# A hybrid RWKV-7 and attention backbone: first inversion placed between the last pairs, two projection tiles moved one stage on, and the recurrence's first loads issued a stage earlier

**Profile.** One profiled execution on the slowest core, in us unless ns is written; L12 is line 12 of the kernel. 1 busy time (PEld: TensorE's weight loads), 2 busy tenths in 40 slices (PEclk: granted clock), 3 DMA queues, 4 the chain that ended last, 5 costly groups with the idle time before them and its releaser, 6 DMA issues. The chain is left out here.

```text
span 2665.2 us, 30601 instructions
## 1 busy us (share of the span) xinstructions
PE 2264.6 (85%) x12110; PEld 1197.5 (45%) x12110; DVE 885.6 (33%) x1800; ACT 439.2 (16%) x800; POOL 230.9 (9%) x442
## 2 busy tenths in 40 slices
PE   5699999898956844668798999998869989999987
PEld 1244444344324512556586444443358854444433
DVE  2014444587834971335402011122131020211112
ACT  2122222222100122322102111110020031111100
POOL 1002222223210000112000000000000000000000
PEclk9699999999968977667799999999989999999999
DMA  9688999996647804350741899999943429999996
GB/s 353 267 319 317 362 368 369 363 357 231 240 191 289 336 31 196 120 193 2 309 150 56 344 421 421 421 421 421 422 168 109 144 110 401 421 421 421 421 421 253
DMA packets 128649, 771.73 MB, mean 290 GB/s; under 512 B 33041, under 2 KB 39169, under 8 KB 43025
## 3 DMA queue, kind: packets, MB, share of 16 engines
q1 hardware_dynamic: 97216, 718.09, 66.6%
q0 software_dynamic: 8448, 41.22, 4.2%
q10 hardware_dynamic: 22864, 10.73, 1.6%
HBM read 727.18 MB, written 42.80 MB: 289 GB/s over the span
## 5 line engine op out<-in xcount | busy, mean ns | idle before, releaser
L1847 PE MATMUL p_gu<-ring,hg 128*64 128x512 f32 x2048 | 455.5, 601 | 24.3 <-DMA ring<-in_experts 22.9
L460 PE MATMUL p_in<-hT,wring 128*128 128x512 f32 (+1 forms) x960 | 381.9, 545 | 5.5 <-DVE rkv L762 2.6
L1847 PEld LDWEIGHTS p_gu<-ring,hg 128*64 128x64 f32 x2048 | 148.9, 138 | 308.5 <-issue 306.3
L460 PEld LDWEIGHTS p_in<-hT,wring 128*128 128x128 f32 x960 | 178.4, 193 | 216.7 <-issue 203.4
L1868 PE MATMUL p_d<-ring,uT 128*64 128x512 f32 x1024 | 228.3, 595 | 4.6 <-DMA ring<-in_experts 2.4
L427 PE MATMUL p_mod<-mring,scol 128*32 128x512 f32 x1280 | 182.6, 655 | 50.5 <-DMA mring<-in_mod_w 26.8
L2036 DVE TENSOR_TENSOR act_g<-act_g,p_gu 64x512 f32<-64x512 f32 x32 | 22.1, 692 | 529.0 <-ACT act_g L1939 529.0
L1883 PE MATMUL p_x<-comb,mixT 128*128 128x256 f32 x512 | 127.6, 392 | 12.1 <-DVE x L2023 5.8
L1868 PEld LDWEIGHTS p_d<-ring,uT 128*64 128x64 f32 x1024 | 71.4, 137 | 144.7 <-issue 130.7
L2031 DVE COPY mixT<-p_d 64x1024 f32<-64x1024 f32 x32 | 39.3, 1227 | 268.3 <-PE p_d L1868 268.3
L1825 PE MATMUL p_x<-mixT,htok 128*128 128x256 f32 x512 | 117.2, 389 | 5.8 <-DVE mixT L2013 5.8
(11 more groups left out here) (306 smaller groups left out, 2351.9 us busy)
## 6 DMA issues: line engine op xcount, KB each, us to landing
ring<-in_experts SPq DMA_DIRECT2D x384, 1024.0 KB, 19.6
mring<-in_mod_w SPq DMA_DIRECT2D x192, 1024.0 KB, 7.8
wring<-in_w_in SPq DMA_DIRECT2D x38, 1024.0 KB, 8.5
scratch_rec<-rec POOLq DMA_DIRECT2D x8, 3848.0 KB, 14.1
rec_rc<-scratch_rec SPq DMA_DIRECT2D x8, 3592.0 KB, 16.2
ring<-in_w_out SPq DMA_DIRECT2D x16, 1024.0 KB, 20.8
ring<-in_f_out SPq DMA_DIRECT2D x16, 1024.0 KB, 19.6
scratch_tri<-rec POOLq DMA_DIRECT2D x128, 32.0 KB, 2.3
```

Of the source, the lines that this page charges most:

```text
L460: mm = pe.matmul(p_in[:, bank, 0:cols.stop - cols.start], wring[:, slot, k * P:(k + 1) * P], hT[:, k, cols], start=k == 0, stop=k == KT - 1)
L1847: mm = pe.matmul(p_gu[side * C:side * C + C, j % 2, :], hg[:, (j // 4) % 2, k, (j % 4) * CAP:(j % 4 + 1) * CAP], w[side][:, kk * NB:(kk + ...
```

**Old kernel.**

| what | value |
|---|---|
| median of 3 runs | 2664.34 us (2663.22 to 2665.37) |
| the profiled execution's own time | 2666.82 us |
| its span | 2665.2 us |
| mean granted TensorE clock | 0.917 |
| busy: TensorE, VectorE, ScalarE, GpSimd | 2264.6, 885.6, 439.2, 230.9 us |

**Task.**

```python
m_lat = (s_lat @ mod_w[l] + mod_b[l])[:, None, :]
...
p_ctx = h_ctx @ w_in
p_lat = h_lat @ w_in
pa_c = centred_shift(p_ctx[..., :A_COLS], mu_prev, mu_next)
...
def wkv7_scan(s0, r, w, k, v, a, b, reverse):
    def step(s, inp):
        r_t, w_t, k_t, v_t, a_t, b_t = inp
        sa = jnp.einsum('bhij,bhj->bhi', s, a_t)
        s = s * w_t[:, :, None, :] + sa[..., None] * b_t[:, :, None, :] + v_t[..., None] * k_t[:, :, None, :]
        return s, jnp.einsum('bhij,bhj->bhi', s, r_t)
...
for d, rev in enumerate((False, True)):
    s_c, y_c = wkv7_scan(s0, rc, dec_c, k_c, vc, -kkc, kkc * a_c, rev)
    _, y_l = wkv7_scan(s_c, rl, dec_l, k_l, vl, -kkl, kkl * a_l, rev)
    ys_l.append(y_l)
...
k_all = jnp.concatenate([kc, kl], axis=1)
v_all = jnp.concatenate([vc_b, vl_b], axis=1)
p = jax.nn.softmax(q @ k_all * scale)
out_lat = jnp.concatenate([ya_l, p @ v_all], axis=-1) @ w_out
```

**Change tried.** Of the four attention tiles that the input stage projected (keys and values of all 512 tokens), the two of the values move to the attention stage, with their blocks of mod_w. The first inversion's steps between the last three pairs go from (7, 2, 4), (7, 2, 4), (4, 1, 2) to (11, 3, 6), (6, 2, 4), (4, 1, 3); 8 more come before the last pair's chunk matrices, and the last 14 behind them. A record is stored in two parts. In the attention stage, the queue of SyncE loads the records and inverses of the first two pairs once the projections are done; for that, the tiles of the early stages and of the recurrence share one piece of memory (the arena). In the recurrence, the chunk-wise addition to W and the addition to y are each one VectorE instruction over 128 partitions instead of two over 64, and y lies in another tile. Plain renamings and the raised semaphore counts that follow from the split store are left out below.

```diff
-EARLY_TILES = 4
+EARLY_TILES = 2
 BATCH = HP // 2
+STEPS = ((11, 3, 6), (6, 2, 4), (4, 1, 3))
+STEPS_LAST = 8
...
+CUT = BONUS_AT
+
+
+H_AT = 2 * NB + M_RING * SLOT
+W_AT = H_AT + KT * T2
+ARENA = W_AT + W_RING * SLOT
+INV_AT = 2 * NB
+INV_LEN = 2 * 2 * 4 * C
+AKV_AT = INV_AT + 4 * INV_LEN
+VREV_AT = AKV_AT + 2 * 8 * 2 * C
+FIRST_REC = ARENA - 2 * CUT
...
+    def load_record(self, eng, hp, out, full):
+        eng.dma_start(out, self.d["rec"][hp][:, 0:CUT]).then_inc(full, 16)
+
+    def load_inverse(self, eng, hp, out, full):
+
+
+        for dr in range(2):
+            for odd in range(2):
+                eng.dma_start(out[rows_of(odd), dr].rearrange("s h k t -> s (h k) t"),
+                              self.d["inv"][hp:hp + 1, dr, :, :, odd].rearrange("o h k s t -> s (o h k) t")
+                              ).then_inc(full, 16)
...
                 for dr in range(2):
+                    if dr:
+                        pool.wait_ge(t_evac, hp * 3 + 1)
+                        pool.dma_start(d["rec"][bass.ds(hp, 1)][0, :, 0:DIR_LEN], rec[:, 0:DIR_LEN]
+                                       ).then_inc(rec_stored, 16)
...
-                pool.dma_start(d["rec"][bass.ds(hp, 1)][0], rec[:]).then_inc(rec_stored, 16)
+                pool.dma_start(d["rec"][bass.ds(hp, 1)][0, :, DIR_LEN:REC_LEN], rec[:, DIR_LEN:REC_LEN]
+                               ).then_inc(rec_stored, 16)
...
+            for n in range(EARLY_TILES):
+                mod_store(MOD_FIRST + 4 * MOD_PAIRS + n, n % 2)
+            record_out(HP - 1)
             pool.wait_ge(inverted, INVERTED)
             pool.dma_start(d["inv"][0:BATCH].rearrange("hp d h k e s t -> (hp d h k e) (s t)"),
                            b.tri.rearrange("p s t -> p (s t)")).then_inc(inv_stored, 16)
-            record_out(HP - 1)
-            for n in range(2, EARLY_TILES):
-                mod_store(tail + n, n % 2)
             pool.wait_ge(inv_stored, 16)
-            pool.wait_ge(rec_stored, 16 * HP)
+            pool.wait_ge(rec_stored, 32 * HP)
             pool.wait_ge(tri_stored, 256 * HP)
-            for q in range(2):
-                pool.wait_ge(mod_stored[q], 16 * (tail + EARLY_TILES))
...
-            for n in range(2):
+            for n in range(EARLY_TILES):
                 if n == 1:
                     pe.wait_ge(in_evac, 3 * HP + 2)
                 attention_tile(n)
             chunk_matrices(HP - 1)
-            for n in range(2, EARLY_TILES):
-                attention_tile(n)
...
-                if n == 2:
-                    act.wait_ge(inv_stored, 16)
...
-                pair(hp, beside=(7, 2, 4) if hp < MOD_PAIRS else (4, 1, 2))
+                pair(hp, beside=STEPS[hp - BATCH - 1])
+            invert(STEPS_LAST)
+            tail(HP - 1)
             invert(C)
             b.inversion_diagonal(dve, inverted)
-            tail(HP - 1)
...
+            sp.wait_ge(tile_ready, 12 - EARLY_TILES)
+            sp.wait_ge(mod_used, 4 * 2 * MOD_BLOCKS)
+            for g in range(2):
+                at = FIRST_REC + g * CUT
+                b.load_record(sp, g, b.arena[:, at:at + CUT], b.rec_first[g])
+                at = INV_AT + g * INV_LEN
+                b.load_inverse(sp, g, b.arena[:, at:at + INV_LEN].rearrange(
+                    "p (d h k t) -> p d h k t", d=2, h=2, t=C), b.inv_first[g])
             sp.wait_ge(inverted, INVERTED)
             sp.dma_start(d["inv"][BATCH:HP].rearrange("hp d h k e s t -> (hp d h k e) (s t)"),
                          b.tri.rearrange("p s t -> p (s t)")).then_inc(inv_stored, 16)
             sp.wait_ge(inv_stored, 16)
+            for g in range(2):
+                sp.wait_ge(b.rec_first[g], 16)
+                sp.wait_ge(b.inv_first[g], 64)
...
+                lo = 0 if n < 4 else T
                 for k in range(KT):
-                    mm = pe.matmul(p_in[:, n % 2, 0:T], wring[:, t % 3, k * P:(k + 1) * P],
-                                   hT[:, k, T:T2], start=k == 0, stop=k == KT - 1)
+                    mm = pe.matmul(p_in[:, n % 2, 0:T2 - lo], wring[:, t % 3, k * P:(k + 1) * P],
+                                   hT[:, k, lo:T2], start=k == 0, stop=k == KT - 1)
...
+                if j < 2:
+                    act.wait_ge(b.mod_stored[j], 16 * FIRST)
...
+    arena = b.arena
+    rec = [arena[:, FIRST_REC:ARENA].rearrange("p (g n) -> p g n", n=CUT), b.sb("rec_rc", [P, 2, CUT], st)[:]]
+    inv = arena[:, INV_AT:AKV_AT].rearrange("p (s g d h k t) -> p s g d h k t", s=2, g=2, d=2, h=2, t=C)
+    akv = arena[:, AKV_AT:VREV_AT].rearrange("p (g i h t) -> p g i h t", g=2, i=8, t=C)
+    vrev = arena[:, VREV_AT:VREV_AT + 2 * 4 * P].rearrange("p (g n) -> p g n", n=4 * P)
...
-            for n, s in ROUNDS:
+            for n, s in ROUNDS[1:]:
...
-                            mm = pe.matmul(p_y[g][ur, odd, (head * 4 + k) * C:(head * 4 + k + 1) * C],
+                            at = (head * 4 + (k ^ dr)) * C
+                            mm = pe.matmul(p_y[g][ur, odd, at:at + C],
...
-            for g in range(2):
-                load_inverse(act, 0, 0, g)
...
+                            new = p_y[g][rows, odd, :].rearrange("p (h k t) -> p k h t", h=2, t=C)
+                            ins = act.activation(akv[rows, g, odd ^ dr:8:2], new, ACT.Copy)
...
-                        for dr in range(2):
-                            c = chunk(i, dr)
-                            rows = half(c)
-                            ins = dve.tensor_tensor(W[rows, g], p_c[g][rows, :, 0:C],
-                                                    akv[rows, g, dr, :, c // 2, :], ALU.add)
-                        ins.then_inc(w_evac[g], 1)
+                        dve.tensor_tensor(W[:, g], p_c[g][:, :, 0:C], akv[:, g, i], ALU.add).then_inc(w_evac[g], 1)
...
-                        for head in range(2):
-                            rows = slice(head * C, head * C + C)
-                            cf, cb = chunk(i, 0) - 4, chunk(i, 1) - 4
-                            lo, hi = min(cf, cb), max(cf, cb)
-                            out = y[rows, hp, lo:hi + 1:hi - lo, :]
-                            new = p_y[g][rows, :, 0:C]
-                            if cf > cb:
-                                new = new[:, ::-1, :]
-                            if i < 6:
-                                ins = dve.tensor_copy(out, new)
-                            else:
-                                ins = dve.tensor_tensor(out, new, out, ALU.add)
+                        cf, cb = chunk(i, 0) - 4, chunk(i, 1) - 4
+                        lo, hi = min(cf, cb), max(cf, cb)
+                        out = y[:, hp, lo:hi + 1:hi - lo, :]
+                        new = p_y[g][:, :, 0:C]
+                        if cf > cb:
+                            new = new[:, ::-1, :]
+                        if i < 6:
+                            ins = dve.tensor_copy(out, new)
+                        else:
+                            ins = dve.tensor_tensor(out, new, out, ALU.add)
...
+    b.y = b.mixT[:, 0:HP, :].rearrange("p h (c t) -> p h c t", t=C)
+    both, early = ExitStack(), ExitStack()
+    b.arena = arena = b.sb("arena", [P, ARENA], both)[:]
...
+    b.stage = arena[:, 0:2 * NB].rearrange("p (k n) -> p k n", n=NB)
+    b.mring = arena[:, 2 * NB:2 * NB + M_RING * SLOT].rearrange("p (k n) -> p k n", n=SLOT)
+    b.hT = arena[:, H_AT:W_AT].rearrange("p (k t) -> p k t", t=T2)
...
+    build_recur(b)
+    both.close()
```

More of the change, by code:

```diff
@@ L86, with rows_of @@
 REC_LEN = GATE_AT + T
+CUT = BONUS_AT
[7 more added lines that the diff above has]
+FIRST_REC = ARENA - 2 * CUT
+assert VREV_AT + 2 * 4 * P <= FIRST_REC
+def rows_of(odd):
+    return slice(0, C) if odd else slice(C, P)
 def g_at(head, c):
@@ L380, in pair @@
                 if not first:
-                    pool.wait_ge(rec_stored, hp * 16)
+                    pool.wait_ge(rec_stored, hp * 32)
                     pool.wait_ge(tri_stored, hp * 256)
@@ L402, in _ @@
                 pair(hp, mods=False)
-            tail = MOD_FIRST + 4 * MOD_PAIRS
-            for n in range(2):
-                mod_store(tail + n, n)
+            for n in range(EARLY_TILES):
+                mod_store(MOD_FIRST + 4 * MOD_PAIRS + n, n % 2)
+            record_out(HP - 1)
             pool.wait_ge(inverted, INVERTED)
@@ L693, in pair @@
                 if not first:
-                    act.wait_ge(rec_stored, hp * 16)
+                    act.wait_ge(rec_stored, hp * 32)
                 act.activation(rec[:, GATE_AT:GATE_AT + T], p_lo[:, 1, 0:T], ACT.Copy).then_inc(z_used, 1)
@@ L715, in _ @@
             values_flipped(HP - 1)
-            for n in range(2, EARLY_TILES):
-                attention_evacuate(n)
         @block.vector
@@ L856, in pair @@
                     if dr == 0 and not first:
-                        dve.wait_ge(rec_stored, hp * 16)
+                        dve.wait_ge(rec_stored, hp * 32)
                         dve.wait_ge(tri_stored, hp * 256)
@@ L1142, in build_recur @@
     y = b.y
```

(51 more changed lines are left out.)

**Predicted.** Four stretches ahead of the expert stream were taken as bound by waits or latency; gains of 12 (end of input stage), 33 (start of recurrence) and 19 us (chunk steps) sum to 64, so 2600 us, range 2584 to 2618.

**Outcome.** The edit saved 2.6% of the run time.

The changed kernel takes 2596.53 us (median of 4 runs, 2588.28 to 2599.39) against 2664.85 us before: a ratio of 0.974, with a 95% interval of 0.9717 to 0.9762. A second set gave 2594 us (median of 5 runs) and a ratio of 0.9728 (0.9716 to 0.9741); a sixth execution of that set, in a slow state, took 7819.31 us and is left out of both. The profiled execution took 2588.28 us with a span of 2586.7 us, and is the shortest of its set; the profile of the repeated kernel has a span of 2591.4 us.

What follows compares the result with a forecast made beforehand.

Steps and rivals of the forecast that it cites:

- Start of the recurrence: Recurrence start: inverses loaded under the softmax remove ScalarE's 42.21 us wait except turning and outer products; about 33 us gained.
- Chunk steps: Recurrence steps: halved W additions shorten each group's chain, halved y additions free VectorE for W; about 19 us gained.
- the additions to y: Chunk steps: halved, they free VectorE for W by some 0.6 us in 16 steps.
- The W additions: Chunk steps: four per step, 1.21 us; halved, they shorten each group's chain by 0.3 us in 32 steps.
- Input and attention stage: End of input stage through projections: attention starts 43 us earlier, about 37 us of TensorE work moves there; net gain 12 us.
- the seven steps placed earlier: Input stage: inversion steps moved ahead lengthen pair 5, where VectorE is nearly full, by about 8 us.
- The strongest way to the other side: Input stage ends no sooner, moved tiles lengthen attention, early loads delay the second inverse's store: about 2685 us; slower 0.03.

Runs made afterwards that it cites:

- the repeated kernel: The changed kernel run once more with no edit; ratio 0.9728 (0.9716 to 0.9741) to the kernel before, median 2594 us.

**Why the prediction was right, and which of its terms were off.**

The forecast was 2600 us, in a range of 2584 to 2618, as a sum of 12 us at the end of the input stage and in the projections, 33 us at the start of the recurrence and 19 us in its chunk steps. Measured were 2596.5 us, 68 us less than before (72.5 by the ratio of the second set). The time and the direction were right. Two of the three terms were off, on opposite sides: the chunk steps gave about 11 us more than forecast, and the placement about 5 less. That the sum came within 4 us is in part luck.

The main cause is the recurrence, which fell from 238.1 to 172.7 us, in two nearly equal parts. With the first records and inverses alone loaded in the recurrence again, the kernel took 2630.2 us, 37 us more than the changed kernel. With the addition to W alone split in two again it took 2605.4 us, 12 more, and with the addition to y alone split again 2612.0 us, 18 more. With the placement of the inversion and of the value tiles alone put back it took 2600.5 us, 6 or 7 more, which is at the edge of the two intervals. The four add to 74 us and the change as a whole gave 72.5. Each of the differences is known to some 5 us only, so the sum does not show whether the parts are independent.

**Start of the recurrence, forecast 33 us: right.** The step was that ScalarE's wait of 42 us for issuing and loading the first inverses would go, and leave only the turning and outer products. With the loads back in the recurrence, ScalarE was held 41.06 us by eight issues of 128 KB each, and the first of the recurrence's four rounds took 79.4 us instead of 46.7. That is 32.7 us in the traces, and 37 by the ratios. It is more than a wait for data: TensorE also had to wait until ScalarE, the queue that issued the loads, was free to copy its results. In the attention stage, SyncE makes the same eight issues in 8.79 and 3.69 us, four each behind one record, and nothing waits for SyncE there. The Trainium skill, in "DMA: Bandwidth & Descriptors", section "Issuing engines are not separate DMA queues", says that DMAs of all issuing engines run on the same 16 engines and that the issuing time is usually small beside the DMA itself. The trace agrees with the first: the eight issues took 41.06 us on ScalarE while the four records of 3592 KB that SyncE had issued kept the 16 engines 98% busy, and in the same trace seven such issues took 4.78 us when no record was under way. The second did not hold here: those 41.06 us of issuing stood in the chain.

**Chunk steps, forecast 19 us: too small.** The forecast halved two VectorE instructions of each step, the addition to W (0.3 us in 32 steps) and the addition to y (0.6 us in 16). The mechanism was right, and its size was off in two ways. The kernel before and the changed one with its loads put back differ in the recurrence by the additions and not by the loads, and show 238.1 against 206.2 us, so 32 us in the traces; by the runs that split one addition each it is 30.

First, the additions to y were reckoned at 0.6 us in 16 steps, as a delay of W. Where the clock was up in both, a step with an addition to y took 4.6 us with the split addition and 3.8 without: 0.8 us, or 13 us in 16 steps instead of 10. VectorE's timeline shows the same 0.8 us: with the addition split, W starts 1.24 us behind the first addition to y, and with it merged 0.44 us; in both kernels the additions to y of both groups stand ahead of W. The W additions were reckoned at 0.3 us in 32 steps; at the lower clock a step without y fell from 3.8 to 3.5 us, which is that number.

Second, the forecast left the clock where it was. In the last round the granted clock rose from 0.72 to 1.00 of full speed when the same 644 matmuls came in 35.1 us instead of 45.7, and the steps without y, changed by 0.3 us, fell from 3.9 to 2.9. Either addition alone, split again, took the last round's clock back to 0.79 (W) or 0.72 (y) and its time from 35.1 to 41.0 or 42.2 us; with y split, the steps whose instructions had not changed took 3.5 us instead of 2.9. And with idle matmuls beside the split addition to y, the clock was 1.00 again and the steps with y took 4.6 us instead of 5.3 to 5.8. Within the changed kernel's own trace, a step without y took 3.5 us in rounds 1 to 3 where the clock was at 0.50 (1.2 GHz), and 2.9 us in the last round at 1.00 (2.4 GHz), with the same instructions. The Trainium skill, "TensorE: Matmul & The Clock Gate", Part 1, says that the clock is gated by how busy TensorE has been; the last round agrees in that its clock was 0.72, 0.72, 0.79 and 1.00 where the same matmuls took 45.7, 42.2, 41.0 and 35.1 us, and 1.00 where idle matmuls were added. An estimate of what the clock is worth is 6 of the 19 us that the trace with y split shows, the 19.3 less the 13 of instruction time. No run turned this into a gain: the idle matmuls lengthened other steps, and the kernel took 2611.9 us with them and 2612.0 without.

**Input and attention stage, forecast 12 us: the order was right, the parts were not.** The forecast said that the seven steps placed earlier lengthen the pairs by 8 us, the attention stage starts near 782, its projections take 37 us longer, and the norms start near 927, no longer held by the second inversion. The traces show 4 us for the pairs (from the reciprocal of the third pair from the end to that of the next took 73.3 us instead of 69.0), a start at 780.1, 36.9 us more for the projections, and norms from 923.1 to 929.9 in the six profiles with this placement. The lengthening of the pairs was half of what was forecast; the others are right or nearly so. But the 12 us were put down to the placement, and with the placement alone undone the norms began at 931.2 and not at 939.4: some 4 us of the gain come from GpSimd's last wait for stored blocks, which the change drops and the forecast did not count. This is read from the times of two traces and was not tried alone, and the rest may be chance. What the placement itself gives is small because the attention stage turned from a wait for VectorE into a wait for the projections: VectorE idles 29 us ahead of the norms, where it was the last to come before. The 45 us won at the end of the input stage were paid back with 36.9 us of moved TensorE work.

**The strongest way to the other side, about 2685 us, did not come.** Its steps were that the input stage would end no sooner and that the early loads would hold back the store of the second inversion's result until their gain was lost. The attention stage began 45 us earlier. The store was issued behind the early loads, at 935 to 943 us, and landed 15.3 us after its issue began, some 69 us before the recurrence, so the early loads held nothing back.

What stays open is the spread of the changed kernel, 2588 to 2599 us where the kernel before keeps within 7. The rounds of the recurrence repeat within 0.3 us in the two profiles of the changed kernel. The time from the norms to the recurrence falls in two groups in the six profiles with early loads: 95.0 to 95.9 us in four of them, with a granted clock from 960 to 990 us of 0.82 to 0.84, and 100.6 and 100.7 us in two, with 0.66 and 0.68. In the two without early loads it was 94.3 us, at a clock of 0.76 and 0.98. So in these six the spread goes with the clock in the attention stage; what sets that clock, and whether the early loads have a part in it, was not separated.

**What to carry to other kernels.**

Where a chain runs through several engines in short turns, count what one turn costs at both levels of TensorE's clock, and expect a shorter turn to give more than its own instructions when it brings the clock up; padding the waits with idle matmuls brings the clock up too, but the padding stands in the chain. Move loads away from an engine that the chain needs and from a moment at which large transfers are under way: the issuing alone can hold the engine. When work is moved to fill a wait, ask what then comes last in both places; here 45 us won in one stage became 6 or 7 us at the end.

**What the runs showed of the hardware.**

A VectorE addition of two operands took as long over 128 partitions as over 64, 290 against 289 ns (medians of W's additions in the two traces), for twice the elements. The Trainium skill, "VectorE: DVE Perf Modes", section "Why `tensor_reduce` can't reduce along partition axis", says that each partition's lane is an independent pipeline, and the trace agrees. What I had not expected is the price of issuing a small load on ScalarE in the rounds: seven issues of 128 KB each took 8.5 to 10.8 us together in the changed kernel, and they stand in the chain of every round but the last, as ScalarE's timeline of the changed kernel shows:

```profile
1034.93 8.52 ACTq L166 DMA_DIRECT2D arena<-scratch_inv  x7
...
1078.95 10.84 ACTq L166 DMA_DIRECT2D arena<-scratch_inv  x7
...
1124.52 10.64 ACTq L166 DMA_DIRECT2D arena<-scratch_inv  x7
```

The records of the next round were being loaded beside them, with the 16 DMA engines 97% busy or more; where no record was under way, in the kernel before and in the one with the loads put back, seven issues took 4.77 and 4.78 us. The steps with the issues took 10 to 12 us instead of 3.5, so by estimate about 24 us that the changed kernel still has.
